# Expert stage with the tokens stationary on four column tiles, and the weights streamed once in 1 MB units through a ring of nine

## What was changed

The eight experts become two quads of four. Each pass takes up to 96 tokens of every expert, in three rounds of 32; the number of passes (1 to 3) is computed on the chip from the largest expert's count. The tokens are now the stationary operand, 32 of each of four experts on the four 32-column tiles of the array, and the weights are the moving operand, 512 columns at a time. Gate and up of one group of 256 hidden columns, for four experts, are 8 units of 1 MB (one for each 128 rows of the input); down is 4 units. Hidden comes out with tokens on partitions and is turned by matmuls with the identity; the down products are added in SBUF by VectorE. Units go through nine slots of 1 MB, four of them loaded ahead of the routing. Each pass starts with a gather of all its tokens for both quads, and the scatter of the second quad stands at its end. The last layer's embedding weights become the last four units of the stream.

The core of the diff (the code that it replaces, which stands above, and small tables are left out):

```diff
+UNIT_SLOTS = 9
...
+NE, QUAD, BLOCK, ROUNDS, GROUPS = 8, 4, 32, 3, 14
+CAP = ROUNDS * BLOCK
+MAX_PASSES = -(-S // CAP)
+Unit = namedtuple("Unit", "group kind i")
+
+
+def mixture_units():
+
+
+    total = NE // QUAD * GROUPS
+    units = []
+    for n in range(total + 1):
+        if n < total:
+            units += [Unit(n, "up", k) for k in range(KT)]
+        if n:
+            units += [Unit(n - 1, "down", i) for i in range(4)]
+    return units
+
+
+def mixture_stream(gate, up, down, last):
+
+
+    out = np.empty((len(mixture_units()) + 4, P, QUAD, BANK), np.float32)
+    for at, (group, kind, i) in enumerate(mixture_units()):
+        q, g = group // GROUPS, group % GROUPS
+        for j in range(QUAD):
+            e = q * QUAD + j
+            if kind == "up":
+                rows, cols = slice(i * P, (i + 1) * P), slice(g * S, (g + 1) * S)
+                out[at, :, j, 0:S], out[at, :, j, S:2 * S] = gate[e, rows, cols], up[e, rows, cols]
+            else:
+                rows = slice(g * S + i % 2 * P, g * S + (i % 2 + 1) * P)
+                out[at, :, j] = down[e, rows, i // 2 * BANK:(i // 2 + 1) * BANK]
+    for c in range(2):
+        w = pack(last[:, c * BANK:(c + 1) * BANK])
+        for half in range(2):
+            out[len(mixture_units()) + 2 * c + half] = w[:, 4 * half:4 * half + 4]
+    return out.reshape(-1, P, QUAD * BANK)
...
-    def first_pieces(self, sp):
-        for s in range(2):
-            sp.dma_start(self.slot(s), self.stream[s]).then_inc(self.prog.slot_loaded[s], 16)
+    def first_units(self, sp, branch_sum):
+        for i in range(AHEAD):
+            if i == 2:
+                sp.wait_ge(branch_sum, 12)
+            sp.dma_start(self.slot(i), self.stream[i]).then_inc(self.prog.unit_loaded[i], 16)
...
             @ph.block.sync
             def _(sp):
+                n_passes = passes(sp)
+                with sp.Fori(0, n_passes) as k:
+                    after = sp.value_load(table[0:1, 1:1 + MAX_PASSES][:, bass.ds(k, 1)], min_val=0, max_val=len(units))
+                    sp.wait_ge(pass_open, k + 1)
+                    for i in range(AHEAD, len(units)):
+                        if i >= UNIT_SLOTS:
+                            wait_released(sp, k, i - UNIT_SLOTS)
+                        sp.dma_start(slot(i), stream[i]).then_inc(prog.unit_loaded[i % UNIT_SLOTS], 16)
+                    for i in range(AHEAD):
+                        wait_released(sp, k, (loads[i] - 1) * UNIT_SLOTS + i)
+                        sp.dma_start(slot(i), stream[bass.ds(after + i, 1), :, :].rearrange("g p c -> p (g c)"))\
+                          .then_inc(prog.unit_loaded[i], 16)
 
             @ph.block.tensor
             def _(pe):
+                def wait_unit(k, i):
+                    s = i % UNIT_SLOTS
+                    pe.wait_ge(prog.unit_loaded[s], k * (16 * loads[s]) + 16 * (i // UNIT_SLOTS + 1))
+
+                def gather(k, q):
                     for i in range(KT):
+                        if q:
+                            pe.wait_ge(xg_by[i % 2], k * KT + i // 2 + 1)
+                        elif i == 4:
+                            pe.wait_ge(side.taken, 2 * TB)
                         for b in range(TB):
+                            last = pe.matmul(psum[:, i, 0:W], xn[:, b, i * P:(i + 1) * P], pick[:, b, q, :], start=(b == 0), stop=(b == TB - 1))
+                        last.then_inc(gathered, 1)
+
+                def up(k, i):
+                    u = units[i]
+                    wait_unit(k, i)
+                    m = by_expert(slot(i))
+                    if u.group % GROUPS == 0:
+                        pe.wait_ge(xg_by[u.i % 2], k * KT + u.group // GROUPS * 4 + u.i // 2 + 1)
+                    for r in range(ROUNDS):
+                        if u.i == 0 and u.group:
+                            pe.wait_ge(hidden_ready, k * TILES + ROUNDS * (u.group - 1) + r + 1)
+                        for j in range(QUAD):
+                            last = pe.matmul(psum[part(j), r, :], xg[:, u.i, u.group // GROUPS, r * P + BLOCK * j:r * P + BLOCK * (j + 1)],
+                                             m[:, j, :], start=(u.i == 0), stop=(u.i == KT - 1))
+                        if u.i == KT - 1:
+                            last.then_inc(tile_ready, 1)
+                    if u.i < KT - 1:
+                        last.then_inc(unit_used, 1)
+
+                def turn(k, n):
+                    pe.wait_ge(hidden_ready, k * TILES + ROUNDS * (n + 1))
+                    if n:
+                        pe.wait_ge(down_taken, k * DOWNS + 2 * ROUNDS * n)
+                    for c in range(2):
+                        for r in range(ROUNDS):
+                            for j in range(QUAD):
+                                last = pe.matmul(psum[part(j), 6 + c, r * P:(r + 1) * P], hidden[:, r, c * P + BLOCK * j:c * P + BLOCK * (j + 1)],
+                                                 prog.ident, start=True, stop=True)
+                        last.then_inc(turned[c], 1)
+
+                def down(k, i):
+                    u = units[i]
+                    n, c = u.i // 2, u.i % 2
+                    wait_unit(k, i)
+                    m = by_expert(slot(i))
+                    if u.i == 0:
+                        for by in range(2):
+                            pe.wait_ge(hT_by[by], k * groups + u.group + 1)
+                        if u.group == 1:
+                            pe.wait_ge(weights_copied, k * 3 + 3)
+                        if u.group == GROUPS:
+                            pe.wait_ge(rows_added, k * 8 + 4)
+                    for r in range(ROUNDS):
+                        if u.i == 2 and r == 2:
+                            pe.wait_ge(down_taken, k * DOWNS + 2 * ROUNDS * u.group + 1)
+                        for j in range(QUAD):
+                            last = pe.matmul(psum[part(j), down_bank(n, r), :], hT[:, c, r * P + BLOCK * j:r * P + BLOCK * (j + 1)], m[:, j, :],
+                                             start=(c == 0), stop=(c == 1))
+                        if c:
+                            last.then_inc(down_ready, 1)
+                    if not c:
+                        last.then_inc(unit_used, 1)
+
+                def turn_weights(k):
+                    pe.wait_ge(weighted, k + 1)
+                    pe.wait_ge(down_taken, k * DOWNS + 2 * ROUNDS)
+                    for n in range(12):
+                        q, r, b = n // 6, n // 2 % 3, n % 2
+                        last = pe.transpose(psum[:, 3 + n // 4, n % 4 * P:(n % 4 + 1) * P], pick_w[:, b, q, r * P:(r + 1) * P], prog.ident)
+                        if n % 4 == 3:
+                            last.then_inc(weights_turned, 1)
+
+                def scatter(q, b, n, bank):
+                    for r in range(ROUNDS):
+                        last = pe.matmul(psum[:, bank, :], turned_w[:, 6 * q + 2 * r + b, :], acc[:, r, n * BANK:(n + 1) * BANK],
+                                         start=(r == 0), stop=(r == ROUNDS - 1))
+                    last.then_inc(scattered, 1)
 
...
+                n_passes = passes(pe)
+                with pe.Fori(0, n_passes) as k:
+                    pe.wait_ge(pass_open, k + 1)
+                    pe.wait_ge(picks_ready, k + 1)
+                    gather(k, 0)
+                    gather(k, 1)
+                    pe.wait_ge(xg_by[0], k * KT + 6)
+                    pe.wait_ge(xg_by[1], k * KT + 5)
+                    for i, u in enumerate(units):
+                        if u.kind == "down":
+                            if u.group == groups - 1 and u.i == 0:
+                                turn(k, u.group)
+                            down(k, i)
+                            continue
+                        if u.i == 2 and u.group:
+                            turn(k, u.group - 1)
+                        if u.i == 4 and u.group == 2:
+                            turn_weights(k)
+                        if u.i == 4 and u.group == GROUPS + 1:
+                            pe.wait_ge(hT_by[0], k * groups + GROUPS + 1)
+                            for b in range(TB):
+                                for n in range(2):
+                                    scatter(0, b, n, 3 + 2 * b + n)
+                        up(k, i)
+                    for n in range(2):
+                        pe.wait_ge(down_taken, k * DOWNS + 2 * ROUNDS * (groups - 1) + ROUNDS * (n + 1))
+                        for b in range(TB):
+                            scatter(1, b, n, (0, 1, 2, 4)[2 * n + b])
+                for i in range(AHEAD):
+                    pe.wait_ge(prog.unit_loaded[i], n_passes * (16 * loads[i]) + 16)
...
+                with act.Fori(0, passes(act)) as k:
+                    for q in range(2):
+                        for i in range(0, KT, 2):
+                            act.wait_ge(gathered, k * (2 * KT) + q * KT + i + 1)
```

(193 more changed lines are left out.)

103 lines of the change are left out of this document (20 added, 83 removed).

## What the kernel has to compute

```python
D_MODEL, SEQ, N_EXPERTS, TOP_K, FF_EXPERT, MOE_BLOCK = 1024, 256, 8, 2, 3584, 128

def moe_swiglu(x2d, w_router, w_gate, w_up, w_down):      # x2d: 256 x 1024
    logits = jnp.dot(x2d, w_router).astype(jnp.float32)
    top_logits, top_e = lax.top_k(logits, TOP_K)
    top_w = jax.nn.softmax(top_logits, axis=-1).reshape(-1)
    ...                      # tokens sorted by expert, in blocks of one expert each
    def expert_block(args):
        xb, e = args
        return (jax.nn.silu(xb @ w_gate[e]) * (xb @ w_up[e])) @ w_down[e]
    ...
    y = jax.ops.segment_sum(y_rows[dest] * w_sorted[:, None], tok_sorted, num_segments=n_tok)

# in second_block, layer 1:
        h = h + moe_swiglu(u2, ...)
        e = rms_norm(p[i] @ ple_proj[i], ple_norm_g[i])
        h = h + jax.nn.sigmoid(h @ ple_gate[i]) * e
```

## The kernel as it stood

| | |
|---|---|
| time, median of 3 (lowest to highest) | 3770.77 us (3767.3 to 3770.96) |
| span of the profiled execution | 3772.9 us |
| TensorE busy | 3672.5 us, 97% |
| VectorE, ScalarE, GpSimd busy | 713.9, 521.9, 168.8 us |
| mean granted TensorE clock | 0.978 |
| HBM read | 661.42 MB, 176 GB/s over the span |
| pieces of expert weights | 224, of 1536 KB |

### Its profile

One profiled execution on the slowest core, in us unless ns is written; L12 is line 12 of the kernel. 1 busy time (PEld: TensorE's weight loads), 2 busy tenths in 40 slices (PEclk: granted clock), 3 DMA queues, 4 the chain that ended last, 5 costly groups with the idle time before them and its releaser, 6 DMA issues. The chain is left out here.

```text
span 3772.9 us, 48107 instructions
## 1 busy us (share of the span) xinstructions
PE 3672.5 (97%) x20679; PEld 2717.5 (72%) x20679; DVE 713.9 (19%) x1588; ACT 521.9 (14%) x1278; POOL 168.8 (4%) x155
## 2 busy tenths in 40 slices
PE   8999999999999999999999989999999999999999
PEld 6756677776567676765775767568888888888886
DVE  1012300101400146231002552320110100101001
ACT  1013300101300223121003322110000000000000
POOL 0000000000000003010011220010000000000000
PEclk9998999999999999899999988999999999999999
DMA  6422143433243321134324112458778777787773
GB/s 276 167 108 79 67 167 139 162 134 135 79 169 138 151 90 56 47 143 192 147 112 165 45 57 95 160 210 292 283 271 297 276 286 287 272 298 276 286 287 145
DMA packets 57356, 664.53 MB, mean 176 GB/s; under 512 B 7904, under 2 KB 8544, under 8 KB 11520
## 3 DMA queue, kind: packets, MB, share of 16 engines
q1 hardware_dynamic: 52704, 651.25, 45.6%
q10 hardware_dynamic: 4512, 11.24, 0.8%
HBM read 661.42 MB, written 1.05 MB: 176 GB/s over the span
## 5 line engine op out<-in xcount | busy, mean ns | idle before, releaser
L3583 PEld LDWEIGHTS psum<-arena,ring 128*128 128x128 f32 x7168 | 834.7, 191 | 104.0 <-issue 102.4
L3583 PE MATMUL psum<-arena,ring 128*128 128x128 f32 x7168 | 836.3, 274 | 1.4 <-DVE arena L3709 1.4
L620 PE MATMUL psum<-xT_norm,ring 128*128 128x256 f32 x3520 | 769.2, 379 | 0.0
L620 PEld LDWEIGHTS psum<-xT_norm,ring 128*128 128x128 f32 x3520 | 669.1, 190 | 112.1 <-issue 23.9
L3591 PE MATMUL psum<-ring,arena 128*128 128x512 f32 x896 | 420.3, 593 | 0.0
L631 PE MATMUL psum<-ring,arena 128*128 128x512 f32 x880 | 386.6, 592 | 0.0
L631 PEld LDWEIGHTS psum<-ring,arena 128*128 128x128 f32 x880 | 167.2, 190 | 187.0 <-issue 184.2
L3704 DVE TENSOR_TENSOR arena<-arena,psum 128x128 f32<-128x128 f32 x224 | 64.9, 290 | 1083.1 <-ACT arena L3666 1083.0
L679 DVE TENSOR_TENSOR arena<-arena,psum 128x256 f32<-128x256 f32 x110 | 46.3, 421 | 1060.3 <-ACT arena L660 1060.3
L3591 PEld LDWEIGHTS psum<-ring,arena 128*128 128x128 f32 x896 | 153.6, 191 | 110.9 <-issue 110.9
L3666 ACT ACTIVATE arena<-psum 128x128 f32<-128x128 f32 x224 | 62.6, 279 | 1142.5 <-PE psum L3583 1142.5
(11 more groups left out here) (545 smaller groups left out, 2837.1 us busy)
## 6 DMA issues: line engine op xcount, KB each, us to landing
ring<-in_moe_w SPq DMA_DIRECT2D x224, 1536.0 KB, 6.9
ring<-in_ffn_w SPq DMA_DIRECT2D x50, 3072.0 KB, 10.1
ring<-in_merge_w SPq DMA_DIRECT2D x16, 2048.0 KB, 8.4
ring<-in_feat_w SPq DMA_DIRECT2D x12, 2048.0 KB, 8.5
ring<-in_ffn_w SPq DMA_DIRECT2D x15, 1024.0 KB, 10.3
ring<-in_ev_in_w SPq DMA_DIRECT2D x4, 2048.0 KB, 8.0
ring<-in_od_in_w SPq DMA_DIRECT2D x4, 2048.0 KB, 7.8
ring<-in_merge_w SPq DMA_DIRECT2D x8, 1024.0 KB, 11.6
```

Source lines behind the costliest of these rows:

```text
L620: last = pe.matmul(prog.psum[:, t, m * S:(m + 1) * S], wm[:, k, t * P:(t + 1) * P], prog.xT[:, k, :], start=(k == 0), stop=(k == KT - 1))
L3583: last = pe.matmul(psum[:, s % 2, x * P:(x + 1) * P], m[:, x, i, :], xg[:, i, :], start=(i == 0), stop=(i == KT - 1))
```

## A guess before measuring

TensorE bound the expert stage; afterwards its bound and the transfers' nearly meet at about 1000 us. With head and tail, 1240 us become about 1045, moving the end 195 us, a little more with hidden turns: 3565 us, range 3495 to 3710.

## Timing with the edit

The kernel took 3480.22 us, median of 4 runs (3467.94 to 3492.34), against 3770.86 us for the kernel before beside it (3767.3 to 3783.31). The profiled execution took 3467.94 us, the fastest of the four.

A forecast was written before the change was run, and what follows sets the result against it.

The forecast's parts named there:

- the four column tiles run side by side: Expert stage matmuls: a 1 MB unit costs 2.6 to 3.3 us, so 336 units with turns take 907 to 1140 us.
- the bound of the transfers: Expert stage weights: at about 368 GB/s at full share, 352 MB need 957 us, nearly meeting TensorE's bound.
- the loss where it was to meet TensorE: Expert stage: some loss where the TensorE and transfer bounds nearly meet, so about 1000 us.
- head and tail: Added around the stream: gather about 20 us, table some 5 us; last turn, down and scatter some 20 us.
- turns that the deeper ring would hide: Expert stage: the end moves by 195 us, a little more where the ring hides the turning of hidden.
- The rivals for a slower end: Two ways to a slower kernel: over 96 tokens for one expert, or tiles overlapping only in pairs; chance of slower 0.13.
- an expert with over 96 tokens: Expert stage: passes double and every weight goes through twice, about 4560 us; strongest way to slower, which had 0.13 in all.
- the tiles overlap only in pairs: Expert stage matmuls: 5.1 us a unit, about 4300 us; called less likely, within the 0.13 for slower.

## Looking back

### Why the direction was right and the gain was 290 us rather than 206

**The main cause of the outcome.** TensorE sets the stage before and after, and the change takes some 300 us of work from it by doing 96 padded tokens of each expert in place of 128. Up and gate went from 7168 instructions at 112 ns, 803 us, to 5376 at a quarter of 0.43 us, 578 us; down from 896 at 0.43 us, 385 us, to 2688 at a quarter of it, 289 us. That is 225 + 96 = 321 us less. The turning of hidden gives back 42 us; gather and scatter together take 42 us where they took 59, by these groups of the kernel before (line, engine, form, count | busy us, mean ns of one | idle before):

```profile
L3569 PE MATMUL psum<-arena 128*128 128x128 f32 x256 | 29.9, 274 | 0.0
L3613 PE MATMUL psum<-arena 128*128 128x512 f32 x64 | 28.9, 594 | 0.8 <-DVE arena L3718 0.8
```

The sum is 296 us less, and from the first gather to the end the profiles show 298 us (1281.1 and 982.9). The proof is a fourth round: with the matmuls of the third round done twice, so that TensorE works as for 128 tokens, the kernel took 3772.43 us, a ratio of 0.9978 to the kernel before (0.996 to 0.9995). The whole gain was gone. From the first gather to the end the fourth round cost 288.7 us; the other 9.5 of the 298 us are what all else in the change comes to.

**Why the operands had to change places for it.** The kernel before with 96 tokens in its jobs in place of 128, and nothing else changed, took 3767.26 us, ratio 0.9973 (0.9954 to 0.9993). With weights stationary, an instruction of 128 weight columns waits for their load, 112 ns, whether 96 or 128 token columns move. With a quarter of the weight columns left out besides, the load took 85 ns and the kernel 3605.1 us, ratio 0.9572. With 32 tokens stationary and 512 weight columns moving, a load takes 0.13 us for four tiles, beside 0.43 us of moving, and is hidden.

**Right: the four column tiles run side by side.** The prediction took this from small 32-column matmuls on four tiles, which came every 10 ns, and put a unit at 2.6 to 3.3 us and 336 units with the turns at 907 to 1140 us. The trace has four 512-column instructions per 0.43 us, 24 x 0.43 / 4 = 2.6 us a unit. From the first up (2504.0) to the end of the last down (3420.4) it took 916 us, with 10.6 us for the first quad's scatter in it, so some 906 us for up, down and turns. That is the lower end of the estimate: nothing was lost between the tiles.

**Wrong: the bound of the transfers, and the loss where it was to meet TensorE.** This is the step that failed. The prediction read 287 GB/s at a busy share of 0.78 and 298 at 0.81, divided, got 368 GB/s at full share, and so 957 us for 352 MB, above the 907 us of TensorE. It then took about 1000 us for the stream. But the share doesn't grow in proportion to the rate. It was 0.84 at 297 GB/s with the third round done twice, 0.98 at 388 with three rounds, and 1.01 at 420 with most of the third round left out, where TensorE did wait for transfers, 92 us in all. At 420 GB/s the transfers need 839 us, less than TensorE's work, and with three rounds the trace has no wait of TensorE for a transfer. The stream took 916 us, set by TensorE, not 1000, and these 84 us are in size nearly the whole 85 us by which the kernel beat the forecast of 3565 us. What raises the share at a low rate wasn't looked into. The trace of the kernel before held the warning, in the first gather of the stage, where the ring was being filled (window: us, busy times, clock, share, GB/s):

```profile
2491.82:2495.55 3.73, 3.73 (x33) 3.54 (x31) 0.00 (x0) 3.42 (x7) 0.00 (x0) 1.00 0.99 422
```

422 GB/s stood there before the change. The Trainium skill, "DMA: Bandwidth & Descriptors", section "Where 436 GB/s comes from", puts the ceiling of the 16 ports at 435.2 GB/s; the 420 GB/s of the run with most of the third round left out lies just below it. The ceiling itself no run here shows.

**Right, or nearly: head and tail.** The forecast charged 20 us for the gather of 64 instructions and 5 for the table of passes that is computed ahead of it, and 20 us at the tail. The gather measured 20.9 us, and TensorE was idle for 0.3 us in front of it. At the tail the last turn took 1.5 us with 0.8 us of waiting on either side, which lies within the 916 us, and the second quad's scatter half of 21.1 us, so 14 us together. The first quad's scatter, the other half, stood in no term of the forecast. Head and tail outside the stream thus took some 31 us where 45 were charged; against that, the forecast had taken off some 11 us more than its sum, for turns that the deeper ring would hide.

**The ring was no cause.** With six slots of 1 MB, the same 6 MB as before, the kernel took 3479.85 us and 982.9 us from gather to end, equal to nine slots. That the transfers went from 287 to 390 GB/s is a result of the faster TensorE and no source of the gain: with the third round done twice they ran at 297.

**The rivals for a slower end** didn't come about. One was an expert with over 96 tokens, which would double the passes and the transfers; the number of expert transfers, 340, shows a single pass. The other was that the tiles overlap only in pairs; they overlap by fours, as the 0.43 us for four instructions show.

**Still open.** The runs after the change spread over 24 us (3467.94 to 3492.34). With nine slots and with six the time from gather to end was equal to 0.1 us, while the start of the gather moved by 16 us (2483.2 and 2499.1), so the spread seems to lie in the code ahead of the stage. The granted clock goes with it: over the whole run it was 0.98 in the fastest execution and 0.972 in the slowest. In the two profiles it was 0.95 with nine slots and 0.92 with six from 1200 to 1600 us, and 0.94 and 0.90 from 2200 to 2480 us. Why it differs between executions isn't shown.

### What to carry to other kernels

With few tokens for each weight, count TensorE's time by the slower of the two: loading the stationary operand, or moving the other past it. Here it paid to make the small operand stationary on column tiles and to move the big one, and the cost followed the tokens in steps of 32. Don't extrapolate a transfer rate from its busy share; look for the fastest short burst in the trace, or take some of TensorE's work away and measure. When two bounds come close, a run that adds a known amount of work to one of them tells which one sets the time: here 288 us of TensorE work added gave 288.7.

### What the runs showed of the hardware that was not expected

- Float32 matmuls with 128 stationary columns don't get faster when the moving columns go from 128 to 96 (3.73 and 3.71 us for 32); the spacing follows the stationary columns, 112 ns for 128 and 85 ns for 96.
- The busy share of the DMA engines is no linear measure of the rate: 0.78 at 287 GB/s, 0.84 at 297, 0.98 at 388, 1.01 at 420.
- Column tiles that share all 128 rows move four separate streams of float32 weights at no loss, four instructions in the 0.43 us of one, and that beside transfers of 390 GB/s into the same memory.
